# Dilated attention with queries, outputs and denominators laid out by position modulo 4, and shorter value tiles

## The edit

The columns of a unit's queries, scores, outputs and denominators are ordered by position modulo 4, and then by position. The copies that put queries into `qst` read every fourth column and write runs; the last multiplication of a unit writes `mixed` in the order of positions. The masks have the new order, are larger (1792 columns instead of 576) and are loaded by themselves after the queries. A value tile has 37 blocks instead of 48, those that a batch reads, and the first is asked for when the fifth pooling chunk is done, not the sixth. Some weights of the output projection change slots, and one of them is loaded later. The weights that TensorE loads from `kT` keep their strides.

```diff
@@ -79,10 +79,16 @@
 _o = 0
-for _n, _w in [("ones", 128), ("m0", 512), ("m16", 64)]:
+for _n, _w in [("ones", 128)]:
     CB[_n] = (_o, _w)
     _o += _w
 CB_W = _o
+MK = {}
+_o = 0
+for _n, _w in [("first", 512), ("near", 512), ("by4", 512), ("by16", 256)]:
+    MK[_n] = (_o, _w)
+    _o += _w
+MK_W = _o
 CF = {}
...
@@ -116,6 +109,28 @@
     return cb, cf
+def _masks(half):
+    mk = np.zeros((128, MK_W), np.float32)
+    k = np.arange(128)[:, None]
+    q = np.arange(128)[None, :]
+    kk = np.arange(128)[:, None, None, None]
+    qq = 4 * np.arange(32)[None, None, None, :] + np.arange(4)[None, :, None, None]
+    ge = np.broadcast_to(kk >= qq, (128, 4, 2, 32)).astype(np.float32)
+    le = np.broadcast_to(kk <= qq, (128, 4, 2, 32)).astype(np.float32)
+    start = ge.copy()
+    start[:, :, 0, :] *= float(half)
+    o, w = MK["first"]; mk[:, o:o + w] = np.concatenate([start.reshape(128, 256), le.reshape(128, 256)], axis=1)
+    o, w = MK["near"]; mk[:, o:o + w] = np.concatenate([ge.reshape(128, 256), le.reshape(128, 256)], axis=1)
+    o, w = MK["by4"]
+    mk[:, o:o + w] = np.concatenate([(k >= q) * float(half), k <= q, k >= q, k <= q], axis=1)
+    o, w = MK["by16"]
+    m = (k <= 64 + np.arange(256)[None, :] // 4).astype(np.float32)
+    m[:64] *= float(half)
+    mk[:, o:o + w] = m
+    return mk
...
@@ -324,8 +343,9 @@
         self.qT = self.mixed[:, 8:16, :]
-        vA = sb("vbufA", [128, 48, 256], BF16, ws[8])
-        self.vbuf = [vA, sb("vbufB", [128, 48, 256], BF16, H), sb("vbufC", [128, 48, 256], BF16, ws[0]), vA]
+        vA = sb("vbufA", [128, 37, 256], BF16, ws[8])
+        self.vbuf = [vA, sb("vbufB", [128, 37, 256], BF16, H), sb("vbufC", [128, 37, 256], BF16, ws[0]), vA]
+        self.mkt = sb("amask_t", [128, MK_W], BF16, ws[7])
         self.pT = [sb("pT%d" % i, [128, 512], BF16, H + 24576 + 1024 * i) for i in range(4)]
...
@@ -333,7 +353,7 @@
         wt = [T + 4096 * i for i in range(8)]
-        self.wo_off = [ws[i] for i in (6, 7, 14, 15, 0, 1, 2, 3, 4, 5, 8, 9, 10, 11, 12, 13)]
+        self.wo_off = [ws[i] for i in (6, 14, 15, 13, 0, 1, 2, 3, 4, 5, 8, 9, 10, 11, 12, 7)]
         self.wo = [sb("wo%d" % i, [128, 2048], BF16, self.wo_off[i]) for i in range(16)]
...
@@ -512,9 +532,10 @@
         kT, qT = self.kT, self.qT
-        m0 = self.cb("m0")
-        first = m0[:, 0:256].unsqueeze(1).to_broadcast([128, 2, 256])
-        later = m0[:, 256:512].unsqueeze(1).to_broadcast([128, 2, 256])
+        by4 = self.mk("by4")
+        by_r = lambda ap: ap.rearrange("p (r m) -> p r m", r=4)
+        qh = qT[:, h, 0:1024]
+        ob = self.bank[4 + unit % 2]
         q0 = 512 * hf
...
@@ -523,11 +544,12 @@
                 for j, kb in enumerate((7 + i, 8 + i)):
-                    col = (ii * 2 + j) * 128
-                    smm.append((slice(col, col + 128), kT[:, h, kb * 128:(kb + 1) * 128], qT[:, h, i * 128:(i + 1) * 128]))
-                    pvs.append((vb[:, kb, hc], slice(col, col + 128), slice((i - 4 * hf) * 128, (i - 4 * hf + 1) * 128)))
-            mask = m0.rearrange("p (a b) -> p a b", b=256) if (hf == 0 and ip == 0) else later
-            out.append(dict(smm=smm, pvs=pvs, mask=mask, inner=256, den=den[:, ip * 256:(ip + 1) * 256].rearrange("p (a b) -> p a b", b=128)))
+                    cols = lambda t, j=j, ii=ii: t[:, j * 256:(j + 1) * 256].rearrange("p (r a m) -> p r a m", r=4, a=2)[:, :, ii, :]
+                    smm.append((cols, kT[:, h, kb * 128:(kb + 1) * 128], by_r(qh)[:, :, 32 * i:32 * i + 32]))
+                    pvs.append((vb[:, kb - 7, hc], cols, by_r(ob[:, :])[:, :, 32 * (i - 4 * hf):32 * (i - 4 * hf) + 32]))
+            mask = self.mk("first" if hf == 0 and ip == 0 else "near").rearrange("p (a b) -> p a b", b=256)
+            out.append(dict(smm=smm, pvs=pvs, mask=mask, inner=256, den=by_r(den[:, :])[:, :, 64 * ip:64 * ip + 64],
+                            sums=[lambda p, j=j: by_r(p[:, j * 256:(j + 1) * 256]) for j in range(2)]))
         qb = 2 + hf
...
@@ -535,16 +557,20 @@
                     col = (ri * 2 + j) * 128
-                    smm.append((slice(col, col + 128), kT[:, h, 512 * blk + r4:512 * blk + 512:4], qT[:, h, q0 + r4:q0 + 512:4]))
-                    pvs.append((vb[:, 16 + blk * 4 + r4, hc], slice(col, col + 128), slice(r4, 512, 4)))
-            out.append(dict(smm=smm, pvs=pvs, mask=first if hf == 0 else later, inner=256,
-                            den=den[:, :].rearrange("p (l r) -> p r l", r=4)[:, 2 * rp:2 * rp + 2, :]))
+                    cols = lambda t, col=col: t[:, col:col + 128]
+                    smm.append((cols, kT[:, h, 512 * blk + r4:512 * blk + 512:4], by_r(qh)[:, r4, 128 * hf:128 * hf + 128]))
+                    pvs.append((vb[:, 9 + (blk - 1) * 4 + r4, hc], cols, ob[:, 128 * r4:128 * r4 + 128]))
+            out.append(dict(smm=smm, pvs=pvs, mask=by4[:, 256 * hf:256 * hf + 256].unsqueeze(1).to_broadcast([128, 2, 256]), inner=256,
+                            den=den[:, 256 * rp:256 * rp + 256].rearrange("p (a b) -> p a b", b=128),
+                            sums=[lambda p, j=j: p[:, :].rearrange("p (a j b) -> p a j b", j=2, b=128)[:, :, j, :] for j in range(2)]))
         smm = []; pvs = []
         for r16 in range(16):
-            smm.append((slice(r16 * 32, (r16 + 1) * 32), kT[:, h, r16:2048:16], qT[:, h, q0 + r16:q0 + 512:16]))
-            pvs.append((vb[:, 32 + r16, hc], slice(r16 * 32, (r16 + 1) * 32), slice(r16, 512, 16)))
-        out.append(dict(smm=smm, pvs=pvs, mask=self.cb("m16")[:, hf * 32:(hf + 1) * 32].unsqueeze(1).to_broadcast([128, 16, 32]), inner=32,
-                        den=den[:, :].rearrange("p (l r) -> p r l", r=16)))
+            r4, j = r16 % 4, r16 // 4
+            cols = lambda t, r4=r4, j=j: t[:, 128 * r4 + j:128 * r4 + 128:4]
+            smm.append((cols, kT[:, h, r16:2048:16], by_r(qh)[:, r4, 128 * hf + j:128 * hf + 128:4]))
+            pvs.append((vb[:, 21 + r16, hc], cols, cols(ob)))
+        out.append(dict(smm=smm, pvs=pvs, mask=self.mk("by16")[:, 128 * hf:128 * hf + 128].unsqueeze(1).to_broadcast([128, 4, 128]), inner=128,
+                        den=den[:, :], sums=[lambda p: p[:, :]]))
         for i, b in enumerate(out):
...
@@ -809,7 +835,7 @@
         for cols, lhsT, rhs in B["smm"]:
-            m = pe.matmul(out=bk[:, cols], lhsT=lhsT, rhs=rhs, start=True, stop=True, skip_group_check=True)
+            m = pe.matmul(out=cols(bk), lhsT=lhsT, rhs=rhs, start=True, stop=True, skip_group_check=True)
         m.then_inc(self.smm.up(b), 1)
...
@@ -824,13 +850,9 @@
         for k, (vl, pcols, ocols) in enumerate(B["pvs"]):
-            pe.matmul(out=self.bank[B["ob"]][:, ocols], lhsT=vl, rhs=p[:, pcols], start=(B["first"] and k == 0), stop=False, skip_group_check=True)
-        if B["inner"] == 32:
-            m = pe.matmul(out=B["den"], lhsT=self.cb("ones"), rhs=p[:, :].rearrange("p (r l) -> p r l", l=32), start=False, stop=True, skip_group_check=True)
-        else:
-            pv_ = p[:, :].rearrange("p (a j b) -> p a j b", j=2, b=128)
-            for j in range(2):
-                m = pe.matmul(out=B["den"], lhsT=self.cb("ones"), rhs=pv_[:, :, j, :], start=(B["first"] and j == 0), stop=False, skip_group_check=True)
+            pe.matmul(out=ocols, lhsT=vl, rhs=pcols(p), start=(B["first"] and k == 0), stop=False, skip_group_check=True)
+        for j, part in enumerate(B["sums"]):
+            m = pe.matmul(out=B["den"], lhsT=self.cb("ones"), rhs=part(p), start=(B["first"] and j == 0), stop=B["last"], skip_group_check=True)
         m.then_inc(self.pv.up(b), 1)
...
@@ -1228,7 +1250,16 @@
                 act.wait_ge(*self.mm("Q", i, gi))
-                act.activation(out=buf[:, lo:hi], in_=self.bk(("Q", i, gi))[:, 0:hi - lo], func=AF.Copy).then_inc(self.evA.up(self.unit["Q", i, gi]), 1)
+                bk = self.bk(("Q", i, gi))
+                if gi == 2:
+                    act.activation(out=buf[:, 1024:1028], in_=bk[:, 256:260], func=AF.Copy)
+                n = min(hi, 1024) - lo
+                act.activation(out=self.by_residue(buf, lo, n), in_=bk[:, 0:n].rearrange("p (m r) -> p r m", r=4),
+                               func=AF.Copy).then_inc(self.evA.up(self.unit["Q", i, gi]), 1)
+    def by_residue(self, buf, lo, n):
+        return buf[:, 0:1024].rearrange("p (r m) -> p r m", r=4)[:, :, lo // 4:(lo + n) // 4]
...
@@ -1526,8 +1557,18 @@
         dve.wait_ge(*self.evD(self.unit[units[1]]))
-        dve.tensor_tensor(out=outs[0], in0=rt[0][:, 0:n], in1=rt[2][:, 0:n], op=ALU.subtract).then_inc(self.rot.up(key, "a"), 1)
-        dve.tensor_tensor(out=outs[1], in0=rt[3][:, 0:n], in1=rt[1][:, 0:n], op=ALU.add).then_inc(self.rot.up(key, "b"), 1)
+        if key[0] == "k":
+            dve.tensor_tensor(out=outs[0], in0=rt[0][:, 0:n], in1=rt[2][:, 0:n], op=ALU.subtract).then_inc(self.rot.up(key, "a"), 1)
+            dve.tensor_tensor(out=outs[1], in0=rt[3][:, 0:n], in1=rt[1][:, 0:n], op=ALU.add).then_inc(self.rot.up(key, "b"), 1)
+            return
```

(39 more changed lines are left out.)

## The program it belongs to

```python
DILATED = ((128, 1), (512, 4), (2048, 16))

def dilated_attention_prompt(q, k, v):
    n, t, h, dh = q.shape
    outs, lses = [], []
    for w, d in DILATED:
        L = t // d
        def to_sub(a):
            return a.reshape(n, L, d, h, dh).transpose(0, 2, 1, 3, 4).reshape(n * d, L, h, dh)
        o, lse = band_attention(to_sub(q), to_sub(k), to_sub(v), w // d)
        outs.append(o.reshape(n, d, L, h, dh).transpose(0, 2, 1, 3, 4).reshape(n, t, h, dh))
        lses.append(lse.reshape(n, d, L, h).transpose(0, 2, 1, 3).reshape(n, t, h))
    return combine_branches(outs, lses)

def trunk_layer(...):
    h = rmsnorm(x, g_mix_pre)
    proj = jnp.einsum('ntd,de->nte', h, w_in)
    ...
    q = rope(q, pos)
    k = rope(k, pos)
    pool_out, pool_state = pool_mix(u, pool_prev, pos, w_pool, pool_scale)
    attn = dilated_attention_prompt(q, k, v)
    ...
    mixed = jnp.concatenate([pool_out, attn.astype(x.dtype).reshape(n, t, ATTN_WIDTH)], axis=-1)
    x = x + rmsnorm(jnp.einsum('nte,ed->ntd', mixed, w_out), g_mix_post)
    x = x + rmsnorm(memory_attention(rmsnorm(x, g_mem_pre), mem_k, mem_v, w_xq, w_xo), g_mem_post)
    hf = jnp.square(jax.nn.relu(jnp.einsum('ntd,df->ntf', rmsnorm(x, g_ffn_pre), w_ff1)))
    x = x + rmsnorm(jnp.einsum('ntf,fd->ntd', hf, w_ff2), g_ffn_post)
```

## Where the time went without the edit

| what | us |
|---|---|
| median of 3 runs (lowest, highest) | 1811.86 (1809.95, 1813.53) |
| profiled execution: time, span of the slowest core | 1812.66, 1811.6 |
| TensorE, VectorE, ScalarE busy over the span | 1628.2, 673.1, 533.6 |
| stretch 380 to 420: TensorE busy, granted clock, share of DMA | 21.37 of 40, 0.81, 1.02 |
| stretch 450 to 494: TensorE busy, granted clock, share of DMA | 30.88 of 44, 0.88, 0.90 |
| attention, 494 to 593: TensorE busy | 92.22 of 99 |
| attention: weight loads, VectorE, ScalarE busy | 85.30, 41.40, 60.29 |
| attention: granted clock, share of DMA | 0.97, 0.89 |
| start of a near batch's scores in two units that follow | 504.98, 510.90 |

### Its profile

How to read it: one execution, slowest core, us unless ns; L and a number is a source line. 1 busy time by engine, 2 the same in 40 slices (tenths; PEclk the granted TensorE clock), 3 DMA queues, 4 the chain that set the end, 5 groups by cost and what they waited for, 6 DMA issues and landing times.

```text
span 1811.6 us, 32125 instructions; the slowest of 8 cores (1787.8 to 1811.6 us)
## 1 busy us (share of the span) xinstructions
PE 1628.2 (90%) x11936; PEld 1114.7 (62%) x11952; DVE 673.1 (37%) x1372; ACT 533.6 (29%) x1016; POOL 69.8 (4%) x138
## 2 busy tenths in 40 slices
PE   4599999985699998866779999999999999999994
PEld 1256565553488887754456666666666666666663
DVE  2212331115544154654410554334553335531157
ACT  2123321110166346546445111221112221123221
POOL 1000000101001000000000000000000000000000
PEclk9799999997899999988889999999999999999997
DMA  9934586996997553489554433424424334244345
GB/s 221 181 96 154 163 163 159 182 172 111 162 229 144 97 157 120 113 178 200 145 94 94 94 68 73 94 53 88 85 57 94 67 74 94 53 88 82 99 119 168
DMA packets 101671, 221.26 MB, mean 122 GB/s; under 512 B 10384, under 2 KB 72336, under 8 KB 96912
## 3 DMA queue, kind: packets, MB, share of 16 engines
q0 software_dynamic: 17488, 111.87, 35.1%
q1 hardware_dynamic: 84032, 107.33, 21.0%
HBM read 287.60 MB, written 43.44 MB: 183 GB/s over the span
## 4 chain that ended last, share of the span: by engine, by line
PE 79%; DMA 9%; DVE 6%; ACT 3%; issue 2%; SPq 0%; ACTq 0%; POOL 0%; DVEq 0%; POOLq 0%
PE bank L1027 24%; PE bank L1058 20%; PE bank L665 7%; PE bank L857 6%; PE bank L652 5%; PE bank L1072 4%; PE bank L742 3%; PE bank L812 2%; PE bank L637 2%; DMA wall<-w_in_l 2%; DMA vbufA<-v_scr 2%; DMA q_scr<-qst 2%; PE bank L827 2%; DMA xr<-xm_r 2%; PE bank L833 1%
## 5 line engine op out<-in xcount | busy, mean ns | idle before, releaser
L1027 PE MATMUL bank<-mixed,w 128*128 128x384 bf16 (+1 forms) x3072 | 454.6, 310 | 18.0 <-DVE mixed L1724 18.0
L1027 PEld LDWEIGHTS bank<-mixed,w 128*128 128x128 bf16 x3072 | 300.8, 98 | 167.1 <-issue 21.1
L1058 PE MATMUL bank<-hid,w 128*128 128x384 bf16 (+1 forms) x2496 | 364.7, 308 | 0.0
L1058 PEld LDWEIGHTS bank<-hid,w 128*128 128x128 bf16 x2496 | 243.3, 97 | 119.3
L1817 DVE TENSOR_TENSOR YA<-YA,bank 128x384 f32<-128x384 f32 (+1 forms) x288 | 138.7, 509 | 409.3 <-PE bank L1058 399.8
L1450 ACT ACTIVATE rl<-bank 128x384 f32<-128x384 f32 (+1 forms) x192 | 87.6, 456 | 585.5 <-PE bank L1027 585.4
L652 PE MATMUL bank<-hT,wall 128*128 128x384 bf16 (+2 forms) x832 | 133.0, 319 | 29.6 <-DVE hT L1513 16.0
L1817 DVE TENSOR_TENSOR YB<-YB,bank 128x384 f32<-128x384 f32 (+1 forms) x288 | 138.3, 509 | 28.5 <-PE bank L1058 19.5
L652 PEld LDWEIGHTS bank<-hT,wall 128*128 128x128 bf16 x832 | 82.4, 100 | 78.0 <-issue 44.9
L857 PE MATMUL bank<-mixed,wo 128*128 128x256 bf16 (+1 forms) x1024 | 119.3, 276 | 3.2 <-DVE mixed L1682 3.2
L665 PE MATMUL bank<-wall,hT 128*128 128x512 bf16 x544 | 120.4, 383 | 0.0
(11 more groups left out here) (153 smaller groups left out, 1237.0 us busy)
## 6 DMA issues: line engine op xcount, KB each, us to landing
w<-w_ff_l POOLq DMA_DIRECT2D x30, 2048.0 KB, 14.7
wall<-w_in_l POOLq DMA_DIRECT2D x32, 512.0 KB, 20.4
x_scr<-Y SPq DMA_DIRECT2D x24, 512.0 KB, 6.9
wo<-w_out_l POOLq DMA_DIRECT2D x16, 512.0 KB, 16.0
x<-xp SPq DMA_DIRECT2D x8, 768.0 KB, 11.1
x<-xm SPq DMA_DIRECT2D x8, 768.0 KB, 9.9
xr<-xm_r SPq DMA_DIRECT2D x12, 512.0 KB, 6.0
xr<-x_scr SPq DMA_DIRECT2D x12, 512.0 KB, 8.4
```

What stands on the lines that cost most here:

```text
L1027: m = pe.matmul(out=bk[:, 0:hi - lo], lhsT=w[:, ft, c, :], rhs=self.mixed[:, c, lo:hi], start=(c == 0), stop=(c == 15))
L1058: m = pe.matmul(out=bk[:, 0:hi - lo], lhsT=self.w2[k % 4][:, cc, dc * 128:(dc + 1) * 128], rhs=self.hid[j % 3][:, cc, lo:hi], start=(cc == ...
```

## On the chip

About level: a run takes 0.27% less time than it did.

The changed kernel takes 1806.3 us (median of 20 runs) against 1811.3 us for the kernel before (20 runs), a ratio of 0.9973 with a 95% interval of 0.9960 to 0.9986: 2.5 to 7 us faster. In the profiled executions the span of the slowest core fell from 1811.6 to 1802.5 us, and the mean span of the eight cores from 1802.0 to 1794.9 us.

What follows compares the result with a forecast made beforehand. Attention was taken as bound by TensorE, busy 92.2 of 99 us. From 1811.9 us, 18 (units) and 8 (first wait) came off and 4 (mask load 3, second head pair's values 1) was added: about 1790; predicted 1789, range 1775 to 1802.

Steps and rivals of the forecast that it cites:

- the first wait: Start of attention: the 8.5 us wait for the first value tiles goes, as they are smaller and asked for earlier; 8 us.
- TensorE's operands: Attention's batches by 4: runs of columns save 0.21, 0.22 and about 0.2 us each; with the last sum, 1.5 of 5.92 us.
- the unsure term: Scores of the batches by 4 in attention: about 0.2 us less each, unsure because the keys stay strided.
- A unit of 4.8 us: Attention, one head's 512 queries over five batches: falls from 5.92 to about 4.8 us, 16 x 1.1 = 18 us.
- the floor: ScalarE in a unit of attention: five exponentials, a logarithm and another exponential, 4.2 us busy, 4.7 us with gaps.
- the small copies of the queries: Extra small copies on VectorE and ScalarE, said to lie off the path; no time counted.
- The values of the second head pair may be needed a little before they land: 1 us: Attention: these values may be needed a little before they land, a loss of 1 us.
- The mask load, 3 us: Before attention: reading 0.9 MB of masks just as the queries' last writes are on the path costs 3 us.
- Everything behind attention only moves: After attention: TensorE runs at its own rate, so this part only moves in time.

## Looking back

### Why the prediction was wrong

The forecast was 1789 us, 22 us faster, with a range of 1775 to 1802; measured were 1806.3 us, 4.9 us faster (ratio 0.9960 to 0.9986). The direction was right, the size was not, and the time lies above the range.

**The main cause of the small gain.** The forecast's terms added up to 22 us, the measured ones to 6.8 us. Three of them fell short by about 6 us each: waits in attention rose by 7.2 us where 1 us was counted, the sixteen units gave 11.8 us and not 18, and the first wait gave 2.2 us and not 8. The waits are the term whose cause a run removed. The change made the attention units shorter and let them start sooner, but the first four of the sixteen units gained nothing: they ended 43.2 us after the pooling projection, against 43.3 us before. At their end TensorE waited for the values of the second head pair, for 1.9 to 11.7 us on seven of eight cores, and on two cores it stood still for 7.2 and 8.4 us while its own instructions were late. Both come from four stores of 1024 rows of 60 bytes (the samples' pooling state), which fill the transfer engines at 61 to 76 GB/s just then. With those stores left out the standing in attention fell from 8.1 to 0.7 us, the first four units ended after 35.2 us, and the ratio to the kernel before went from 0.9973 to 0.9923; leaving them out of the kernel before gave 0.9964. By the profiled executions they cost attention 3.1 us before the change and 8.3 us after it; the times alone are too noisy to show the difference. A ratio of 0.9923 amounts to about 1797 us, inside the range, but a part of it is what the stores cost before the change as well. Asking for the tile ahead of the stores did not help (ratio 0.9988): the standing moved to the third tile and to the instructions.

**TensorE's operands: right.** Outputs and sums of the batches by 4 were to lose 0.21 and 0.22 us each and their scores about 0.2 us. They went from 0.44 to 0.22, 0.43 to 0.22 and 0.46 to 0.24 us, and the last batch's sum from 0.43 to 0.22. The strided weights from the keys, the unsure term, cost nothing. One reading was off, without harm: the products with values of a batch by 4 wrote every fourth column, but read runs of 128.

**A unit of 4.8 us: mis-sized.** It took 5.18 us, so 16 units are worth 16 x 0.74 = 11.8 us and not 18. TensorE's share was right: 5.92 less 1.5 us is 4.4, and with the logarithm left out a unit took 4.46 us. The failed step is the floor, set at ScalarE's busy time plus gaps (4.7 us), with VectorE's write at the end of a unit at nothing: only the small copies of the queries were named, as off the path. At 5.18 us ScalarE still stood idle for 5.7 of 20 us, waiting for scores. The floor is a chain through three engines: once in a unit the logarithm and the exponential of the denominator, VectorE's write behind them, and the mask behind the write stand ahead of TensorE's next products, and TensorE waits, 8.3 us in 13 waits on one core. The change itself made that write longer, from 0.69 to 1.05 us, as it puts the columns back in order. The mask behind it starts as the write ends, 0.59 us after its exponential was done and not 0.23 us. As an estimate from these rows, the longer write is 0.36 of the 0.38 us by which a unit missed 4.8 us, about 6 us in 16 units; no run tested it by itself.

**The first wait, 8.5 us, counted as 8 us: wrong in size and in what it frees.** It was the wait of the slowest core in that one profile. The other seven waited 5.0 us or less, and the mean start of the products moved by 2.2 us. And it did not reach the end: with the value part of the change alone the ratio was 0.9987 (0.9961 to 1.0012). There the products began 2.3 us sooner, and TensorE's standing in attention rose from 0.9 to 3.4 us, on three cores for the second tile and on four for its own instructions.

**"The values of the second head pair may be needed a little before they land: 1 us": the step that failed most, sevenfold.** The standing in attention rose by 8.1 - 0.9 = 7.2 us. I took the earlier need as a small shift, and did not follow when the queue that asks for this tile gets to it, nor what else it carries.

**The mask load, 3 us: not seen.** The queries were back in attention's layout at 417.5 us, against 417.2, and the projection ended at 473.8 us in both.

**Everything behind attention only moves: right,** 1217.3 us against 1217.1.

Put together with the measured terms: 11.8 + 2.2 - 7.2 = 6.8 us, beside 7.5 us measured for attention and 7.2 us for the mean span. That the median of the slowest core gained 4.9 us and not 7 fits the profile, in which three of the cores that came to attention last (476.5 to 478.2 us) waited longest (7.8, 8.8 and 11.7 us) and three that came first waited 3.3 to 5.7 us; this was not tested.

### What to carry to other kernels

When a stage is made faster or starts sooner, list every transfer that it will need, with the time at which it is asked for, what stands ahead of it in its queue and what shares the engines; the gain ends at the first that does not move with it. Take a wait from all cores and not from the slowest, and treat a unit's floor as the longest chain through its engines, not as the busiest engine's sum. When a layout is changed for one engine, look at the instruction that changes it back: here it stood on that chain, though its engine was idle for most of the time. Stores of many short rows are best placed where the transfer engines are idle (not tried here); moving another transfer ahead of them only passed the wait on to the next one.

### What the runs showed of the hardware that was not expected

- Full transfer engines can stop an engine that has all its data, as its instructions come over the same engines. TensorE stood for up to 8.4 us at places that lie 256 instructions apart, while the 60-byte stores filled them. In the kernel with the value tile moved ahead, it stood for 4.54 us inside a group of 16 products, with a 16 KB piece of instructions in transit from 519.6 to 520.8 us. With the stores left out no stand in attention was over 1.8 us.
- A stand like this is paid twice. On one core TensorE stood from 502.2 to 509.4 us; the granted clock was 0.50 from 504 to 512 us, the level of 1.2 GHz, though TensorE worked again from 509.4. Behind a later stop of 0.98 us four score products took 0.43 us, where four of the same group had taken 0.24, with a granted clock of 0.63 and 0.52 in the 4 us from 530.
- Weights read with a stride of 4 elements cost nothing (four scores 0.24 us, against 0.23 with contiguous ones). In products of 128 columns a stride of 4 on one side alone doubled the time: in the operand that is read column by column (scores, 0.46 against 0.24 us), or in the columns written to PSUM (outputs, 0.44 against 0.22 us, and sums, 0.43 against 0.22 us).
- VectorE's multiplication of 128x512 elements took 1.05 us with both operands read 128 elements apart, and 0.69 us with both read in order.
